# Splitting the next unit's products between the masks of a recurrence

## The chip, the core and the metric

The kernel runs on one core of one Trainium2 chip. The metric is device time in microseconds (us) for one execution of the whole program. The core has a matrix engine (PE, TensorE), a vector engine (DVE), a scalar engine (ACT), a general engine (POOL, GpSimd) and a queue for transfers (SP). Each runs its own list of instructions in order. They meet only at semaphores: an instruction that waits holds up all that stands behind it on its engine.

## The reference, cut to what matters

The program is one step of a two-layer network over 640 tokens (128 of context and 512 latent, in five tiles of 128). The part that the change touches is the gated linear recurrence of the first layer, four heads in two directions:

```
b = jnp.cumsum(logf, axis=2)
decay = jnp.exp(jnp.where(mask, b[:, :, :, None] - b[:, :, None, :], -jnp.inf))
attn = jnp.einsum('bnthk,bnshk,bntshk->bnhts', q, k, decay)
o_intra = jnp.einsum('bnhts,bnshv->bnthv', attn, v)
k_dec = k * jnp.exp(b_last[:, :, None] - b)
S = S * g[..., None] + d          # chunk by chunk
o_inter = jnp.einsum('bnthk,nbhkv->bnthv', q * jnp.exp(b), s_prev)
```

Everything else (projections, attention, a mixture of experts in both layers) is the same text in both kernels.

## The kernel before, in words

`build` runs the program as a row of stages with a barrier after each. `hgrn` is the stage of the recurrence. It works through eight units: unit u is head u // 2 in direction u % 2, over all five tiles of 128 tokens. A triangle of 128x128 pairs of positions is covered by seven levels (halves, quarters, down to single neighbours) and the diagonal, so one tile needs eight 128x128 matmuls on factors that were prepared for each level.

For each unit the engines do this:

- POOL (`differences`, L786, L787, L791) subtracts running sums of the logarithms, 14 instructions for seven levels and one for the edge of a tile.
- ACT (`exps`, L876, L879, L881) takes exponentials of these, in three parts (`PARTS`: levels 0 to 2, 3 and 4, 5 and 6) and two edge pieces. `exp_ready` counts the five.
- DVE (`products`, L813, L814, L818) multiplies the exponentials by q and k: 14 level products and then two edge products of 640 columns each. The buffers for levels and edges exist twice, so the products of unit u+1 can be made while PE still reads those of unit u.
- PE (`pairs(t)`, L923, L925) makes the eight 128x128 results of tile t in two PSUM banks; there are two such pairs of banks for five tiles.
- DVE (`mask(u, t)`, L845, L847) multiplies them by masks out of PSUM and folds eight blocks into four.
- PE multiplies the four folded blocks by the values (L959), and adds the part of the state (L963). This text calls it the output matmuls of tile t.
- Between `mask(u, 0)` and `mask(u, 1)` DVE forms the four states (`states`, L831, L837) from PE's L942. For every second unit DVE adds the two directions at the end (L863, L866).

PE's order within a unit is fixed: pairs 0, transposes (L935), pairs 1, the state matmuls (L942), outputs 0, then pairs 2, outputs 1, pairs 3, outputs 2, pairs 4, outputs 3, outputs 4. Pairs 0 of the next unit come only then, and wait for all 14 level products of that unit (`levels_ready`). Pairs of tile t wait for the mask of tile t-2, whose banks they overwrite. POOL's differences of unit u+2 wait for pairs 4 of unit u, whose buffer they overwrite.

DVE's order before, from the code:

```
                mask(u, 1)
                mask(u, 2)
                if u + 1 < UNITS:
                    products(u + 1)
                mask(u, 3)
                mask(u, 4)
```

Of the kernel before, what the change touches and what calls it, by code (L numbers as in the profile page):

```python
# [700 lines left out]
LEVELS = 7  # L701
# [4 lines left out]
def even_views(s, m):  # L706

    v = Memory()
    PJ = m.arena[:, 0:PJ_WORDS].rearrange("p (c n) -> p c n", n=s.N)
    v.u, v.q, v.z = PJ[:, 8:12], PJ[:, 12:16], PJ[:, 16:24]  # L710
    v.kk = PJ[:, 0:8]
    v.o = m.arena[:, 8 * s.N:12 * s.N].rearrange("p (t h v) -> p t h v", t=s.T, h=s.H)
    v.XE = m.arena[:, XE_AT:XE_AT + XE_WORDS].rearrange("p (c t n) -> p c t n", c=8, t=s.T)
    v.GA = m.arena[:, GA_AT:GA_AT + 2 * GA_WORDS].rearrange("p (b l n) -> p b l n", b=2, l=LEVELS)
    z0 = 16 * s.N
    v.GB = m.arena[:, z0:z0 + 4 * s.N].rearrange("p (b e n) -> p b e n", b=2, e=2)
    z0 += 4 * s.N
    v.S = m.arena[:, z0:z0 + 2 * s.T * P].rearrange("p (d t v) -> p d t v", d=2, t=s.T)
    z0 += 2 * s.T * P
    v.kdT = m.arena[:, z0:z0 + 4 * P].rearrange("p (j k) -> p j k", j=4)  # L720
    v.s0 = m.arena[:, S0_AT:S0_AT + 8 * P].rearrange("p (c v) -> p c v", c=8)
    v.masks = m.shift[:].rearrange("p s (e t) -> p s e t", t=P)
    v.masked = m.scale[:].rearrange("p s (e t) -> p s e t", t=P)
    v.conv_w = m.small[:, 32:44].rearrange("p (j c) -> p j c", j=3)
    v.lb_raw = m.small[:, 48:72].rearrange("p (k c) -> p k c", k=3)
    v.lb, v.oml, v.lb_max = m.small[:, 72:80], m.small[:, 80:88], m.small[:, 88:96]
    v.decay = m.small[:, 96:136].rearrange("p (c t) -> p c t", c=8)
    return v


def hgrn(nc, s, m, a, out, j):
# [8 lines left out]
    v = even_views(s, m)  # L740
    T, N, H = s.T, s.N, s.H
    UNITS = 2 * H
    PARTS = [(0, 3), (3, 5), (5, LEVELS)]
    EXPS = len(PARTS) + 2
# [6 lines left out]
    def of(u):  # L751
        return u // 2, u % 2

    def where(u, piece):

        return (0 if piece == "q" else 1) if of(u)[1] == 0 else (1 if piece == "q" else 0)

    with phase(nc, "chain_v diffs_ready exp_ready decay_ready edges_ready levels_ready kT_full kT_used pair_full "
# [5 lines left out]
        def halves(ap, w):  # L764
            r = ap.rearrange("p t (g w) -> p t g w", w=2 * w)
            return r[:, :, :, 0:w], r[:, :, :, w:2 * w]

        def tiled(ap):
            return ap.rearrange("p (t n) -> p t n", n=P)

        @block.gpsimd
        def _(pool):
            def differences(u):

                h, d = of(u)
                off, b = 1 - d, u % 2
                if u >= 2:
                    pool.wait_ge(S.pair_full, T * (u - 1))
                x = X(u)
                for lv in range(LEVELS):  # L780
                    w = P >> (lv + 1)
                    g = P // (2 * w)
                    left, right = halves(x[:, :, off:off + P], w)
                    gl, gr = halves(tiled(v.GA[:, b, lv]), w)
                    R = x[:, :, w:w + (g - 1) * 2 * w + 1:2 * w].unsqueeze(3).to_broadcast([P, T, g, w])
                    pool.tensor_tensor(gl, R, left, ALU.subtract).then_inc(S.diffs_ready, 1)  # L786
                    pool.tensor_tensor(gr, right, R, ALU.subtract).then_inc(S.diffs_ready, 1)  # L787
                if u >= 2:
                    pool.wait_ge(S.o_full, T * (u - 1))
                last = x[:, :, P:P + 1].to_broadcast([P, T, P])  # L790
                pool.tensor_tensor(tiled(v.GB[:, b, 1]), last, x[:, :, off:off + P], ALU.subtract)\  # L791
                    .then_inc(S.diffs_ready, 1)

            for u in range(UNITS):
                differences(u)

        @block.vector
        def _(dve):
            c = Chain(dve, S.chain_v)

            def products(u):

                h, d = of(u)
                b = u % 2
                q, k = v.q[:, h], v.kk[:, 4 * d + h]
                early, late = (k, q) if d == 0 else (q, k)
                for lv in range(LEVELS):
                    part = [l0 for l0, _ in PARTS]
                    if lv in part:
                        dve.wait_ge(S.exp_ready, EXPS * u + part.index(lv) + 1)  # L810
                    w = P >> (lv + 1)
                    gl, gr = halves(tiled(v.GA[:, b, lv]), w)
                    dve.tensor_tensor(gl, gl, halves(tiled(early), w)[0], ALU.mult).then_inc(S.levels_ready, 1)  # L813
                    dve.tensor_tensor(gr, gr, halves(tiled(late), w)[1], ALU.mult).then_inc(S.levels_ready, 1)  # L814
                dve.wait_ge(S.exp_ready, EXPS * (u + 1))
                for piece, src in (("q", q), ("k", k)):
                    g = v.GB[:, b, where(u, piece)]
                    dve.tensor_tensor(g, g, src, ALU.mult).then_inc(S.edges_ready, 1)  # L818

            def states(u):  # L820

                h, d = of(u)
                if u >= 2:
                    dve.wait_ge(S.o_full, T * (u - 1))
                    dve.wait_ge(S.state_out[d], 16 * (u // 2))
                dve.wait_ge(S.delta_full, u + 1)
                dve.wait_ge(S.decay_ready, 1)
                prev = v.s0[:, 4 * d + h]
                for i, t in enumerate(order[d][:3]):
                    nxt = order[d][i + 1] if i < 2 else (4 if d == 0 else 1)  # L830
                    dve.scalar_tensor_tensor(v.S[:, d, nxt], prev, v.decay[:, 4 * d + h, t:t + 1],  # L831
                                             m.ps[:, 5, i * P:(i + 1) * P], ALU.mult, ALU.add)\
                        .then_inc(S.state_ready, 1)
                    dve.wait_ge(S.state_ready, 4 * u + i + 1)
                    prev = v.S[:, d, nxt]

                dve.tensor_copy(v.S[:, d, 0], m.ps[:, 5, 3 * P:4 * P]).then_inc(S.state_ready, 1)  # L837

            def mask(u, t):
                i = T * u + t  # L840
                dve.wait_ge(S.pair_full, i + 1)
                if i >= 2:
                    dve.wait_ge(S.o_full, i - 1)
                pairs = m.ps[:, 2 * (i % 2):2 * (i % 2) + 2, :].rearrange("p b (e t) -> p (b e) t", t=P)
                c(dve.tensor_tensor(v.masked[:, i % 2], pairs, v.masks[:, of(u)[1]], ALU.mult))  # L845
                lower, upper = v.masked[:, i % 2, 0:FOLD], v.masked[:, i % 2, FOLD:2 * FOLD]
                dve.tensor_tensor(lower, lower, upper, ALU.add).then_inc(S.masked, 1)  # L847

            products(0)
            for u in range(UNITS):  # L850
                h, d = of(u)
                mask(u, 0)
                states(u)
                mask(u, 1)
                mask(u, 2)
                if u + 1 < UNITS:
                    products(u + 1)
                mask(u, 3)
                mask(u, 4)
                if d == 1:  # L860
                    dve.wait_ge(S.o_full, T * (u + 1))
                    dve.wait_ge(S.o_copied, h + 1)
                    dve.tensor_tensor(v.o[:, 1:T, h], v.o[:, 1:T, h],  # L863
                                      m.ps[:, 6, :].rearrange("p (t n) -> p t n", n=P), ALU.add)\
                        .then_inc(S.o_added, 1)
                    dve.tensor_tensor(v.o[:, 0, h], v.o[:, 0, h], m.ps[:, 7, 0:P], ALU.add).then_inc(S.o_added, 1)  # L866
# [1440 lines left out]
```

## Time and profile before

| | |
|---|---|
| three timed runs | 4697.94, 4705.1, 4714.69 us; median 4705.1 us |
| the profiled execution | 4705.65 us, its span 4703.6 us |
| busy in that span | PE 4235.0, DVE 3236.7, POOL 1367.3, ACT 928.1 us |
| the recurrence | from 408 to 616 us of the span |

The span is the time from the first to the last instruction of the profiled execution; the two microseconds beside it lie outside the profiled instructions. A busy time is summed over the whole program, so it says little on a stage of some 200 us. The rows further down are therefore taken from that stage.

### The profile page before, as it was taken

The numbers are of one execution on the slowest core, as the hardware profiler recorded it, in microseconds if no ns is written. First come the engines' busy times: TensorE is split into PE (matmuls) and PEld (weight loads), VectorE is DVE, ScalarE is ACT, GpSimd is POOL, SyncE is SP. The second block draws the span as 40 slices with busy tenths as digits, with TensorE's granted clock in tenths as the row PEclk, the third lists the DMA queues.
The fourth block names the chain that finished last, engine by engine and source line by source line (L and its number), as shares of the span: only waits on it lengthen the run. The fifth ranks groups of instructions, "written<-read, shape, count | busy, mean of one in ns | idle before, by whom it ended". The sixth has DMA issues, their size and how long they took to land. (4 is left out here: it accounts for less than half of the span.)

```text
span 4703.6 us, 42696 instructions
## 1 busy us (share of the span) xinstructions
PE 4235.0 (90%) x14022; PEld 2378.3 (51%) x14022; DVE 3236.7 (69%) x5798; ACT 928.1 (20%) x2006; POOL 1367.3 (29%) x1267
## 2 busy tenths in 40 slices
PE   7997789898999989999979699988899998999997
PEld 2556747555656644444433344754566664444443
DVE  3885746898888866556550554689888886656555
ACT  1112212102534520000010242210244442000000
POOL 0003600242111435445410331023211134445442
PEclk9998889999999999999989599999999999999998
DMA  6650035799988999999960003479998899999995
GB/s 206 206 179 24 4 106 108 208 302 265 256 221 240 335 368 392 384 382 388 384 241 24 21 1 85 96 205 306 265 256 218 250 313 368 392 381 392 383 390 218
DMA packets 590541, 1147.79 MB, mean 244 GB/s; under 512 B 52025, under 2 KB 366521, under 8 KB 584047
## 3 DMA queue, kind: packets, MB, share of 16 engines
q1 hardware_dynamic: 383416, 493.73, 35.4%
q0 software_dynamic: 147456, 536.94, 32.7%
q10 hardware_dynamic: 59448, 114.40, 6.9%
q8 instruction: 113, 1.85, 0.2%
q14 instruction: 108, 0.88, 0.1%
HBM read 1040.74 MB, written 104.14 MB: 243 GB/s over the span
## 5 line engine op out<-in xcount | busy, mean ns | idle before, releaser
L1483 PE MATMUL ps<-hT,arena 128*128 128x384 f32 x4096 | 1376.9, 495 | 118.9 <-DVE arena L1714 118.6
L1483 PEld LDWEIGHTS ps<-hT,arena 128*128 128x128 f32 x4096 | 780.1, 193 | 663.1 <-DVE arena L1714 112.3
L1423 POOL DMA_INDIRECT arena<-in_peer_v,small x512 | 550.8, 1076 | 1443.8 <-DVE mod_shift L1741 1353.9
L1419 POOL DMA_INDIRECT arena<-in_peer_u,small x512 | 593.6, 1159 | 780.4 <-DVE tail L1723 452.0
L1530 PE MATMUL ps<-arena 128*128 128x512 f32 x1536 | 696.2, 615 | 97.9 <-DMA arena<-in_peer_v 97.9
L1530 PE MATMUL ps<-arena,mod_scale 128*128 128x512 f32 x1536 | 664.4, 592 | 0.0
L1741 DVE SCALAR_TENSOR_TENSOR mod_shift<-arena,tail,mod_shift 128x1024 f32<-128x1024 f32 x508 | 651.5, 1282 | 13.9 <-DMA arena<-in_peer_v,small 1.7
L1723 DVE CUSTOM_DVE_ANT_0 arena<-arena,h 128x1024 f32<-128x1024 f32 x512 | 616.6, 1213 | 16.3 <-DMA arena<-in_peer_u,small 13.2
L1530 PEld LDWEIGHTS ps<-arena 128*128 128x128 f32 x1536 | 301.2, 198 | 491.2 <-issue 490.2
L1530 PEld LDWEIGHTS ps<-arena,mod_scale 128*128 128x128 f32 x1536 | 291.8, 190 | 367.4 <-issue 367.4
L1748 DVE TENSOR_TENSOR arena<-arena 128x384 f32<-128x384 f32 x128 | 71.2, 556 | 544.4 <-DMA arena<-act_rows 544.4
L1714 DVE STREAM_TRANSPOSE arena<-arena 128x1024 f32<-128x1024 f32 x256 | 317.7, 1241 | 167.1 <-PE ps L1483 110.5
L1559 ACT ACTIVATE arena<-ps 128x384 f32<-128x384 f32 x256 | 125.8, 491 | 969.3 <-PE ps L1483 968.8
L1462 PE MATMUL ps<-hT,arena 128*128 128x256 f32 (+1 forms) x1024 | 287.2, 434 | 0.1
L1599 ACT ACTIVATE tail<-tail 128x8 f32<-128x8 f32 x64 | 13.3, 207 | 1345.1 <-DVE tail L1723 1340.6
L1578 ACT ACTIVATE arena<-arena,h 128x128 f32<-128x128 f32 x768 | 234.9, 388 | 48.0 <-ACT arena L1559 35.1
L1462 PEld LDWEIGHTS ps<-hT,arena 128*128 128x128 f32 x1024 | 190.7, 191 | 71.7 <-DMA arena<-in_peer_w_q 0.3
L578 PE MATMUL ps<-hT,arena 128*128 128x512 f32 x384 | 199.4, 601 | 2.2 <-PEq L70 2.2
L1500 PEld LDWEIGHTS ps<-arena,mod_scale 128*128 128x128 f32 x1536 | 186.3, 192 | 26.3 <-issue 1.7
L786 POOL TENSOR_TENSOR arena<-arena 128x320 f32<-128x320 f32 x56 | 65.1, 1162 | 456.8 <-POOLq L70 405.0
L1588 ACT ACTIVATE arena<-ps 128x512 f32<-128x512 f32 x192 | 185.4, 1062 | 17.3 <-PE ps L1500 17.3
L1500 PE MATMUL ps<-arena,mod_scale 128*128 128x128 f32 x1536 | 187.1, 275 | 0.2 <-ACT arena L1588 0.2
(279 smaller groups left out, 3996.7 us busy)
## 6 DMA issues: line engine op xcount, KB each, us to landing
arena<-in_peer_u SPq DMA_DIRECT2D x1024, 128.0 KB, 5.6
arena<-in_peer_v SPq DMA_DIRECT2D x128, 1024.0 KB, 12.4
act_rows<-arena ACTq DMA_DIRECT2D x256, 192.0 KB, 5.3
gate_rows<-arena ACTq DMA_DIRECT2D x48, 1024.0 KB, 8.0
arena<-gate_rows SPq DMA_DIRECT2D x32, 1536.0 KB, 40.6
arena<-in_w_mod SPq DMA_DIRECT2D x72, 512.0 KB, 3.8
arena<-in_peer_w_q SPq DMA_DIRECT2D x64, 512.0 KB, 11.7
arena<-act_rows SPq DMA_DIRECT2D x32, 768.0 KB, 20.0
```

Source lines behind the costliest of these rows:

```text
L578: pe.matmul(m.ps[:, b, :], lhsT, m.hT[:, k, 0:512], start=first, stop=end)
L1419: pool.indirect_dma_start(u_rows[:, p % U_ROWS], None, u_table, at).then_inc(m.u_landed[p % U_ROWS], 16)
L1423: pool.indirect_dma_start(v_rows[:, p % V_ROWS], None, v_table, at).then_inc(m.v_landed[p % V_ROWS], 16)
L1462: mm = pe.matmul(m.ps[:, c % 2, 0:end - first], w[:, k, c % 4 * P:(c % 4 + 1) * P], m.hT[:, k, first:end], start=(k == 0), stop=(k == KD - 1))
L1483: mm = pe.matmul(m.ps[:, i % 4, 0:ND], u_turned[:, i % 2, k], m.hT[:, k, N0:N], start=(k == 0), stop=(k == KD - 1))
L1500: mm = pe.matmul(m.ps[:, 6 + half, c * P:(c + 1) * P], hot_j[:, n % 2, tok], hot_i[:, n % 2, tok], start=True, stop=True)
L1530: mm = pe.matmul(m.ps[:, o, :], w_in[k // ABLOCK % 2][:, k % ABLOCK, t * P:(t + 1) * P], v_in[v % V_SLOTS][:, k % VBLOCK, half * 512:(half ...
L1578: e = nc.scalar.activation(one, one, ACT.Copy, scale=chosen[:, 2, at:at + 1])
L1588: nc.scalar.activation(gates[:, g % 2, :, at:at + 4].rearrange("p i t -> p t i"), m.ps[:, 6 + half, :].rearrange("p (t i) -> p t i", t=4), ...
L1714: dve.transpose(u_turned[:, i % 2].rearrange("p c (m a) -> p m c a", m=4), u_raw[:, i % U_SLOTS].rearrange("p m (c b) -> p m c b", b=32)). ...
L1723: dve.tensor_tensor_reduce(row, row, m.h[:, p // P], 1.0, 0.0, ALU.mult, ALU.add, dots[:, half % 2, j:j + 1]).then_inc(S.dotted, 1)
L1741: dve.scalar_tensor_tensor(y, row, by, y, ALU.mult, ALU.add).then_inc(S.dve_added, 1)
```

## The change

DVE takes the next unit's level products in three calls, one for each of ACT's three parts, and puts them behind masks 1, 2 and 3 in place of all behind mask 2. The edge products become a function of their own, behind the third call. No instruction is added or left out, and those of the other engines stand in the same order.

```diff
-            def products(u):
+            def products(u, part):
 
                 h, d = of(u)
                 b = u % 2
                 q, k = v.q[:, h], v.kk[:, 4 * d + h]
                 early, late = (k, q) if d == 0 else (q, k)
-                for lv in range(LEVELS):
-                    part = [l0 for l0, _ in PARTS]
-                    if lv in part:
-                        dve.wait_ge(S.exp_ready, EXPS * u + part.index(lv) + 1)
+                dve.wait_ge(S.exp_ready, EXPS * u + part + 1)
+                for lv in range(*PARTS[part]):
                     w = P >> (lv + 1)
...
+            def edges(u):
+                h, d = of(u)
+                b = u % 2
+                q, k = v.q[:, h], v.kk[:, 4 * d + h]
                 dve.wait_ge(S.exp_ready, EXPS * (u + 1))
...
-            products(0)
+            for part in range(len(PARTS)):
+                products(0, part)
+            edges(0)
             for u in range(UNITS):
                 h, d = of(u)
                 mask(u, 0)
                 states(u)
-                mask(u, 1)
-                mask(u, 2)
+                for part in range(len(PARTS)):
+                    mask(u, part + 1)
+                    if u + 1 < UNITS:
+                        products(u + 1, part)
                 if u + 1 < UNITS:
-                    products(u + 1)
-                mask(u, 3)
+                    edges(u + 1)
                 mask(u, 4)
```

On DVE, from mask 1 of unit 0 on, the program before has these rows. L845 and L847 are a mask; the rows with shapes 5x64, 10x32 and so on are level products, level 0 first.

```order
L845 TENSOR_TENSOR mod_scale<-ps,mod_shift 128x1024
L847 TENSOR_TENSOR mod_scale<-mod_scale 128x512
L845 TENSOR_TENSOR mod_scale<-ps,mod_shift 128x1024
L847 TENSOR_TENSOR mod_scale<-mod_scale 128x512
L813 TENSOR_TENSOR arena<-arena 128x5x64
L814 TENSOR_TENSOR arena<-arena 128x5x64
L813 TENSOR_TENSOR arena<-arena 128x10x32
L814 TENSOR_TENSOR arena<-arena 128x10x32
```

The changed program has these rows on DVE at the same place, where L848 and L850 are a mask and L811 and L812 the level products:

```order
L848 TENSOR_TENSOR mod_scale<-ps,mod_shift 128x1024
L850 TENSOR_TENSOR mod_scale<-mod_scale 128x512
L811 TENSOR_TENSOR arena<-arena 128x5x64
L812 TENSOR_TENSOR arena<-arena 128x5x64
L811 TENSOR_TENSOR arena<-arena 128x10x32
L812 TENSOR_TENSOR arena<-arena 128x10x32
L811 TENSOR_TENSOR arena<-arena 128x20x16
L812 TENSOR_TENSOR arena<-arena 128x20x16
L848 TENSOR_TENSOR mod_scale<-ps,mod_shift 128x1024
L850 TENSOR_TENSOR mod_scale<-mod_scale 128x512
```

Six products moved ahead of mask 2.

Further on in unit 0, from the last level on, DVE had the edge products (L818), masks 3 and 4, and then mask 0 of unit 1 with the states behind it:

```order
L813 TENSOR_TENSOR arena<-arena 128x320
L814 TENSOR_TENSOR arena<-arena 128x320
L818 TENSOR_TENSOR arena<-arena 128x640 x2
L845 TENSOR_TENSOR mod_scale<-ps,mod_shift 128x1024
L847 TENSOR_TENSOR mod_scale<-mod_scale 128x512
L845 TENSOR_TENSOR mod_scale<-ps,mod_shift 128x1024
L847 TENSOR_TENSOR mod_scale<-mod_scale 128x512
L845 TENSOR_TENSOR mod_scale<-ps,mod_shift 128x1024
L847 TENSOR_TENSOR mod_scale<-mod_scale 128x512
L831 SCALAR_TENSOR_TENSOR arena<-arena,small,ps 128x128 x3
```

The changed program has there, with L821 for the edge products and L834 for the states:

```order
L848 TENSOR_TENSOR mod_scale<-ps,mod_shift 128x1024
L850 TENSOR_TENSOR mod_scale<-mod_scale 128x512
L811 TENSOR_TENSOR arena<-arena 128x160x2
L812 TENSOR_TENSOR arena<-arena 128x160x2
L811 TENSOR_TENSOR arena<-arena 128x320
L812 TENSOR_TENSOR arena<-arena 128x320
L821 TENSOR_TENSOR arena<-arena 128x640 x2
L848 TENSOR_TENSOR mod_scale<-ps,mod_shift 128x1024
L850 TENSOR_TENSOR mod_scale<-mod_scale 128x512
L848 TENSOR_TENSOR mod_scale<-ps,mod_shift 128x1024
L850 TENSOR_TENSOR mod_scale<-mod_scale 128x512
L834 SCALAR_TENSOR_TENSOR arena<-arena,small,ps 128x128 x3
```

Mask 3 moved ahead of the last four level products and the edges; only mask 4 of the unit is left behind them.

## Rows read from the trace of the kernel before

**Rows 1.** Busy time by engine from 408 to 616 us; last: PE clock, DMA share, GB/s.

```profile
408.00:616.00 208.00, 144.58 (x1120) 141.34 (x1120) 155.31 (x248) 51.83 (x58) 116.84 (x120) 0.84 0.01 3
```

**Rows 2.** Who waited for whom, 405 to 620 us: total us, times, longest.

```profile
PE ps L959 <- DVE mod_scale L847: 40.8, 16, 4.7
DVE mod_scale L845 <- PE ps L925: 23.9, 10, 4.6
```

**Rows 3.** DVE's timeline: mask 0 of unit 0 and of unit 7.

```profile
431.86 1.22 DVE L845 TENSOR_TENSOR mod_scale<-ps,mod_shift 128x1024 f32<-128x1024 f32 x1 [1.17 <-PE ps L925]
...
597.40 1.22 DVE L845 TENSOR_TENSOR mod_scale<-ps,mod_shift 128x1024 f32<-128x1024 f32 x1 [4.63 <-PE ps L925]
```

**Rows 4.** DVE's timeline through unit 4: start, duration, instruction.

```profile
525.77 1.22 DVE L845 TENSOR_TENSOR mod_scale<-ps,mod_shift 128x1024 f32<-128x1024 f32 x1 [0.90 <-PE ps L925]
...
529.05 1.11 DVE L831 SCALAR_TENSOR_TENSOR arena<-arena,small,ps 128x128 f32<-128x128 f32 x3 [1.16 <-PE ps L942]
...
531.66 0.69 DVE L847 TENSOR_TENSOR mod_scale<-mod_scale 128x512 f32<-128x512 f32 x1
532.27 1.22 DVE L845 TENSOR_TENSOR mod_scale<-ps,mod_shift 128x1024 f32<-128x1024 f32 x1
...
534.12 0.48 DVE L813 TENSOR_TENSOR arena<-arena 128x320 f32<-128x320 f32 x1
...
539.75 1.55 DVE L818 TENSOR_TENSOR arena<-arena 128x640 f32<-128x640 f32 x2
541.23 1.21 DVE L845 TENSOR_TENSOR mod_scale<-ps,mod_shift 128x1024 f32<-128x1024 f32 x1
542.47 0.69 DVE L847 TENSOR_TENSOR mod_scale<-mod_scale 128x512 f32<-128x512 f32 x1
...
544.33 0.69 DVE L847 TENSOR_TENSOR mod_scale<-mod_scale 128x512 f32<-128x512 f32 x1
549.64 1.23 DVE L845 TENSOR_TENSOR mod_scale<-ps,mod_shift 128x1024 f32<-128x1024 f32 x1 [4.61 <-PE ps L925]
```

**Rows 5.** PE's timeline in the same unit.

```profile
532.40 1.16 PE L959 MATMUL ps<-h,mod_scale 128*128 128x128 f32 x8 [0.87 <-DVE mod_scale L847]
...
533.62 1.73 PE L923 MATMUL ps<-arena 128*128 128x128 f32 x14
...
535.41 1.06 PE L959 MATMUL ps<-h,mod_scale 128*128 128x128 f32 x8
...
543.22 2.08 PE L959 MATMUL ps<-h,mod_scale 128*128 128x128 f32 x8 [4.75 <-DVE mod_scale L847]
...
545.51 1.91 PE L959 MATMUL ps<-h,mod_scale 128*128 128x128 f32 x8
...
547.64 1.73 PE L923 MATMUL ps<-arena 128*128 128x128 f32 x14
```

**Rows 6.** Busy time and PE clock in short stretches (columns as rows 1).

```profile
543.20:547.60 4.40, 4.38 (x20) 4.38 (x21) 1.79 (x2) 0.00 (x0) 4.40 (x6) 0.50 0.00 0
...
531.40:532.40 1.00, 0.13 (x2) 0.00 (x1) 0.96 (x3) 0.66 (x2) 0.00 (x0) 1.00 0.20 59
...
449.14:452.00 2.86, 2.86 (x13) 2.86 (x14) 1.78 (x2) 0.00 (x0) 2.86 (x4) 0.50 0.00 0
```

**Rows 7.** POOL's timeline: first and last difference of unit 6.

```profile
538.55 3.33 POOL L786 TENSOR_TENSOR arena<-arena 128x320 f32<-128x320 f32 x1 [8.87 <-PE ps L925]
...
552.32 1.25 POOL L791 TENSOR_TENSOR arena<-arena 128x640 f32<-128x640 f32 x1
```

**Rows 8.** DVE's and POOL's timelines in the products of unit 0.

```profile
417.19 1.00 DVE L814 TENSOR_TENSOR arena<-arena 128x320 f32<-128x320 f32 x1
418.11 1.00 DVE L813 TENSOR_TENSOR arena<-arena 128x320 f32<-128x320 f32 x1
...
416.88 0.96 POOL L787 TENSOR_TENSOR arena<-arena 128x320 f32<-128x320 f32 x1
```

**Rows 9.** ACT's timeline: the last exponential for unit 5.

```profile
531.34 0.72 ACT L881 ACTIVATE arena<-arena 128x640 f32<-128x640 f32 x1
```

## The prediction

> **What bounds the kernel now.** The change touches only the recurrence, so the page gives way to views of that stretch. The first is the busy time by stretch [rows 1]. In 208 us PE is busy for 144.58 and DVE for 155.31; neither is full, nothing moves by DMA, and the mean PE clock is 0.84. So two engines wait for each other in turn, and the second view asks who waits for whom [rows 2]. PE waits for DVE's folded masks for 40.8 us in 16 waits, none over 4.7 us, and DVE waits for PE's pairs for 23.9 us in 10 waits, none over 4.6. Both waits of about 4.7 us come once a unit. Mask 0 of unit 0 starts at 431.86 us and that of unit 7 at 597.40 [rows 3], so seven units take 165.54 us, 23.65 each.
>
> The timelines of unit 4 show where both waits stand. DVE runs from mask 0 at 525.77 to the end of mask 4's fold at 544.33 + 0.69 = 545.02 [rows 4]. In these 19.25 us it waits once, 1.16 us for the state matmuls. Then it waits 4.61 us, to 549.64. PE meanwhile has nothing to do while DVE makes products (534.12 to 541.23, 7.11 us) and mask 3 (its fold ends at 542.47 + 0.69 = 543.16): it is idle for 4.75 us and starts outputs 3 at 543.22 [rows 5]. Then come outputs 4 at 545.51 and pairs 0 of unit 5 at 547.64, and only these let DVE go on, 2.00 us after their start. The path of a unit is thus DVE's 19.25 us and, behind mask 4, what PE still has to do.
>
> The third view is the clock. It was 1.00 from 531.40 to 532.40 and 0.50, which is 1.2 GHz, from 543.20 to 547.60 [rows 6]: PE came out of the idle stretch at half rate and stayed there for 4.4 us of work. One unit's outputs take 1.22 us at full clock (532.40 to 533.62) and 2.29 here (543.22 to 545.51) [rows 5]. In the first unit the slow stretch was 2.86 us [rows 6].
>
> **What the change does.** It removes and adds nothing: 14 level products and two edge products per unit keep their shapes, and seven units have them. What moves is where they stand on DVE. Level products cost 0.40 each: 14 of them from 534.12 to 539.75 are 5.63 us, and the edges to 541.23 are 1.48 [rows 4]. DVE's 19.25 us stay 19.25 if every mask finds its pairs done. I check that from the start of mask 0, in unit 4's own times:
>
> - Mask 1 ends and part one would start at 532.27. Its exponentials: even the last edge piece of unit 5 ends at 531.34 + 0.72 = 532.06 [rows 9], so no piece waits for ACT. Six products are 2.41 us; mask 2 starts at 534.68.
> - Mask 2 needs pairs 2, which stand ahead of outputs 1 and were done by 532.40. It takes 1.85 (532.27 to 534.12), to 536.53.
> - Outputs 2 start then: 1.22, then pairs 4 for 1.79 (533.62 to 535.41) [rows 5], done at about 539.6. Part two is four products, 1.61: mask 3 starts at 538.14. Pairs 3 follow outputs 1 and end at 535.41. No wait.
> - Mask 3's fold ends at 540.07, outputs 3 start. Part three and the edges are 1.61 + 1.48, so mask 4 starts at 543.08 and its fold ends at 545.02, where it ended before. Pairs 4 have been done since 539.6.
>
> So DVE's path is as long as it was, and outputs 3 fall out of what PE has to do behind it. They run at about 540.1 to 541.4, under the products. PE then idles for 3.7 us instead of 4.75, and starts outputs 4 at 545.08. What is left is 1.22 for them and 2.00 for pairs 0 and the release.
>
> - *At full clock* mask 0 of unit 5 starts at 545.08 + 1.22 + 2.00 = 548.30, 1.34 us sooner. Seven units: 9.4 us gained.
> - *With the drop* the slow stretch loses half its length. Before, much of it lay under mask 4; now all of it is exposed. At 2.86 us it costs 1.43 and mask 0 starts at 549.73, 0.09 later; at 4.40 it costs 2.20 and 550.50, 0.86 later. Seven units: 0.6 to 6.0 us lost.
>
> I take the drop. The idle stretch shrinks by a quarter only, it is several times the 0.87 us gap that left the clock at 1.00 (531.40 to 532.40 [rows 6]), and PE has two more small gaps just ahead of it (before outputs 2 about 1.1 us, before outputs 3 about 0.5). In the middle of the two bounds that is 3.3 us lost.
>
> One thing more moves: POOL. In unit 4 its first difference is issued at 538.55 and lasts 3.33 us, ending at 541.88, though the last, of twice the size, takes 1.25: it stood behind DVE's unbroken products and got in when mask 3's multiplication out of PSUM began at 541.23 [rows 7, 4]. Its last ends at 553.57, 12.3 us after the edges. Now the edges end one mask later, at about 543.1, so POOL ends at about 555.4, or 0.5 less for one fold fewer in its way. Mask 1's fold of the next unit, 5.89 us behind mask 0 (531.66 against 525.77), comes at 555.6 to 556.4 with the drop: clear of POOL. At full clock it would come at 554.19 and wait up to 1.2 us. ACT's exponentials end a little later for that, but part one is due only 6.5 us after mask 0 and the edges 15.8, so that costs nothing.
>
> **The sum.** 4705.65 (the profiled execution) + 3.3 = 4709.0. That execution lies 0.55 above the median of three, so the median should move to 4708.4.
>
> **Rivals.**
> - *A: the drop stays, little changes.* As above, 0.6 to 6.0 us lost: 4705.7 to 4711.1. Chance 0.70.
> - *B: PE stays fast.* For it: the idle stretch is a us shorter, and work before it is spread better. Against it: both slow stretches shown follow a long idle one, the mean clock of 0.84 [rows 1] says that most units have one, and POOL's last difference then meets mask 1's fold. Between 9.4 us (POOL clear) and 1.0 (it takes 1.2 back each time): 4695.7 to 4704.1. Chance 0.18.
> - *C: DVE and POOL alternate.* In unit 0, where POOL was at work when DVE began, each product took its turn: 0.92 apart instead of 0.40, and POOL's differences are as stretched [rows 8]. If POOL's first difference of a unit gets in ahead of part three, four products and two edges pay 0.53 each, 3.2 us a unit, 22 us in all: 4727; if all 16 were caught, 59 us. It decides if POOL's start, the end of pairs 4, comes ahead of mask 3's fold. By the schedule above pairs 4 end at 539.6 and the fold starts at 538.14 + 1.24 = 539.38; once DVE runs two SBUF operands without a break, the 3.33 us row says that POOL waits. The margin is 0.2 to 0.5 us. Chance 0.06. The Trainium skill (SBUF — State Buffer, "Who interferes with whom" and "SBUF: two separate sides") has the shared port pair as an exclusive lock that goes for a whole instruction to whichever starts first; taken instruction by instruction it would let POOL in after one product here. The traced 3.33 us do not agree with that for an unbroken run of products, while the turns in unit 0 do.
> - *D: the whole wait of 4.61 us goes.* That would be 32 us, 4673. Against it: outputs 4 and pairs 0 stand behind mask 4 in PE's order, and take 3 us at full clock. Chance 0.02.
>
> The remaining 0.04 is for what no row shows.
>
> **The numbers.** A change of less than 0.3%, 14 us, is about what a measurement of this kernel cannot tell from none; the three runs alone span 17 us. To pass it the change must give or take 2.0 us a unit, more than A or B can. So within 0.3% holds A and B less a little for scatter: 0.86. Slower by more: C and scatter, 0.08. Faster by more: D and scatter on top of B's best, 0.06. The range takes in A and B and the scatter of the medians on both sides, but not C's 4727: 4694 to 4720.
>
> **What would show it.** In the profile after, the products of a unit stand in three groups of 6, 4 and 4 at 0.40 each; DVE's longest wait, for pairs 0, stays at 4.5 to 5.5 us (A) or falls to about 3.3 (B). PE's wait ahead of outputs 4 is about 3.7 us, with the clock at 0.50 behind it (A) or 1.00 (B). POOL's first difference of a unit is still over 2 us long. Mask 0 to mask 0 is 23.7 to 24.5 us (A). I am wrong if products of units 1 to 7 take 0.9 us (C), if a mask in the middle of a unit waits for its pairs, or if the time between masks 0 falls below 22.5 us.

## The result and the profile after

| | before | after |
|---|---|---|
| median of 8 runs each | 4699.8 us | 4727.31 us |
| lowest to highest | 4691.49 to 4714.69 us | 4723.18 to 4734.32 us |
| the profiled execution | 4705.65 us | 4727.97 us |

The changed kernel is slower: 1.0052 times the time before, 95% interval 1.0039 to 1.0065. The time is outside the predicted range, and it is the price of rival C.

The loss is in the recurrence. DVE's timeline of the kernel after, at mask 0 of unit 0, of unit 6 and of unit 7:

```profile
432.68 1.23 DVE L848 TENSOR_TENSOR mod_scale<-ps,mod_shift 128x1024 f32<-128x1024 f32 x1 [0.96 <-PE ps L931]
...
597.43 1.23 DVE L848 TENSOR_TENSOR mod_scale<-ps,mod_shift 128x1024 f32<-128x1024 f32 x1 [1.38 <-PE ps L931]
621.44 1.22 DVE L848 TENSOR_TENSOR mod_scale<-ps,mod_shift 128x1024 f32<-128x1024 f32 x1 [4.75 <-PE ps L931]
```

Seven units take 621.44 - 432.68 = 188.76 us, where before they took 165.54 [rows 3]: 23.2 us more. The profiled executions differ by 22.3. Unit 6 alone is about what it was: 24.01 us here, against 23.88 before (573.52 to 597.40). Unit 6 is the only one of the seven in which POOL has no differences to make, since those of unit u+2 are made during unit u and there is no unit 8.

DVE's timeline of the kernel after through unit 3, from mask 0 to mask 0:

```profile
515.33 1.22 DVE L848 TENSOR_TENSOR mod_scale<-ps,mod_shift 128x1024 f32<-128x1024 f32 x1 [5.02 <-PE ps L931]
...
521.83 0.48 DVE L811 TENSOR_TENSOR arena<-arena 128x320 f32<-128x320 f32 x1
...
528.96 0.69 DVE L850 TENSOR_TENSOR mod_scale<-mod_scale 128x512 f32<-128x512 f32 x1
529.57 1.01 DVE L811 TENSOR_TENSOR arena<-arena 128x320 f32<-128x320 f32 x1
530.51 1.01 DVE L812 TENSOR_TENSOR arena<-arena 128x320 f32<-128x320 f32 x1
...
533.31 2.63 DVE L821 TENSOR_TENSOR arena<-arena 128x640 f32<-128x640 f32 x2
535.86 1.21 DVE L848 TENSOR_TENSOR mod_scale<-ps,mod_shift 128x1024 f32<-128x1024 f32 x1
537.11 0.70 DVE L850 TENSOR_TENSOR mod_scale<-mod_scale 128x512 f32<-128x512 f32 x1
542.74 1.22 DVE L848 TENSOR_TENSOR mod_scale<-ps,mod_shift 128x1024 f32<-128x1024 f32 x1 [1.45 <-PE ps L931]
```

Parts one and two run as before (their rows last 0.48 and start 0.40 apart, since neighbours overlap a little). The four products of part three start 0.93 apart and take 533.31 - 529.57 = 3.74 us, where four took 1.61; the edges take 535.86 - 533.31 = 2.55 in place of 1.48 [rows 4]. That is 2.13 + 1.07 = 3.2 us in a unit. POOL's timeline at the same time shows why:

```profile
529.49 0.75 POOL L786 TENSOR_TENSOR arena<-arena 128x320 f32<-128x320 f32 x1 [13.94 <-PE ps L931]
530.20 0.97 POOL L787 TENSOR_TENSOR arena<-arena 128x320 f32<-128x320 f32 x1
...
535.22 1.34 POOL L786 TENSOR_TENSOR arena<-arena 128x320 f32<-128x320 f32 x1
```

The first difference starts 0.08 us ahead of part three's first product and lasts 0.75, where an undisturbed one lasts 0.72 (seen further down), so it got in at once; before, it lasted 3.33 us [rows 7]. From then on the two engines take turns, as they did in unit 0 [rows 8], until mask 4 reads PSUM. PE's timeline shows what that does to the end of the unit:

```profile
529.02 0.39 PE L931 MATMUL ps<-arena 128*128 128x128 f32 x2
529.71 1.16 PE L965 MATMUL ps<-h,mod_scale 128*128 128x128 f32 x8 [0.30 <-DVE mod_scale L850]
...
537.86 2.08 PE L965 MATMUL ps<-h,mod_scale 128*128 128x128 f32 x8 [6.77 <-DVE mod_scale L850]
```

Pairs 4 end at 529.41 and let POOL go at 529.49. Outputs 3 now run at 529.71, under the products, as the prediction had it, but outputs 4 start after 6.77 us of idleness, where 3.7 was forecast. Busy time and clock in the short stretches around that (columns as rows 1), and the sum of the waits from 408 to 640 us, a window that holds the recurrence of the longer kernel:

```profile
535.00:537.80 2.80, 0.00 (x0) 0.00 (x0) 2.77 (x3) 0.00 (x0) 2.80 (x4) 0.50 0.00 0
537.90:541.90 4.00, 4.00 (x21) 4.00 (x22) 0.89 (x2) 0.00 (x0) 4.00 (x7) 0.56 0.00 0
```

```profile
PE ps L965 <- DVE mod_scale L850: 61.6, 30, 6.8
DVE mod_scale L848 <- PE ps L931: 27.9, 10, 5.4
```

PE came out at the lower clock (0.50 of full, 1.2 GHz), as before. Its waits for masks rose from 40.8 to 61.6 us, DVE's for pairs from 23.9 to 27.9 [rows 2].

### The profile page after: what moved, and what is told of

It reads as the page before. It is cut to its first block and busy times, and to the rows that moved or that the text cites. A ratio compares the mean times of both kernels' runs of the same rounds, so it can differ in the third digit from the quotient of the medians.

```text
span 4726.0 us, 42696 instructions
## 1 busy us (share of the span) xinstructions
PE 4231.9 (90%) x14022; PEld 2374.7 (50%) x14022; DVE 3254.6 (69%) x5798; ACT 927.8 (20%) x2006; POOL 1355.7 (29%) x1267
## 5 line engine op out<-in xcount | busy, mean ns | idle before, releaser
L786 POOL TENSOR_TENSOR arena<-arena 128x320 f32<-128x320 f32 x56 | 52.3, 934 | 485.8 <-POOLq L70 406.0
```

## The experiments

The theory after the result: POOL and DVE take turns at SBUF, which both read and write; POOL's first difference of a unit gets in because it asks at the start of a run of products, and the turns cost 3.2 us in each of six units. Rivals: part three is slow for another reason than POOL; or POOL would get in wherever it asks, so that the place of the split is not what matters. The experiments take POOL away from part three, then move its asking through a run of products, and then ask what the rest of the schedule is worth. Ages of a run below are counted from its first product.

**POOL held back until the edges are done** (in `differences`, on the changed kernel):

```diff
                     pool.wait_ge(S.pair_full, T * (u - 1))
+                    pool.wait_ge(S.edges_ready, 2 * u)
```

> The changed kernel, with one wait more on POOL: its differences of unit u+2 start only when DVE has finished the edge products of unit u+1. Theory (port): the 27 us lost are mostly the turns that part three and the edges take with POOL, 3.2 us in each of seven units, 22 us in all. With POOL held back they run at 0.40 us each again and the time comes to within 6 us of before (ratio 0.999 to 1.0015). Rival (order): the loss lies in the split itself, in outputs 4 and pairs 0 that are exposed at half clock; then POOL's start changes nothing and the ratio stays at 1.004 to 1.006.

Measured 4704.13 us, ratio to before 1.0004 (0.9993 to 1.0015), as expected. Its timeline, DVE and POOL:

```profile
546.06 0.48 DVE L812 TENSOR_TENSOR arena<-arena 128x320 f32<-128x320 f32 x1
...
547.67 1.56 DVE L822 TENSOR_TENSOR arena<-arena 128x640 f32<-128x640 f32 x2
...
549.37 0.72 POOL L787 TENSOR_TENSOR arena<-arena 128x320 f32<-128x320 f32 x1 [13.89 <-DVE arena L822]
...
556.21 1.22 DVE L849 TENSOR_TENSOR mod_scale<-ps,mod_shift 128x1024 f32<-128x1024 f32 x1 [4.89 <-PE ps L932]
557.47 1.29 DVE L851 TENSOR_TENSOR mod_scale<-mod_scale 128x512 f32<-128x512 f32 x1
```

Part three is back at 0.40 and the edges at 1.47 for two. So the turns are most of the loss, and in the medians nothing of it is left that is clear of scatter. In the trace something is: its seven units take 172.17 us, 16.6 less than in the changed kernel and still 6.6 more than before, which the interval, up to 1.0015 or 7 us, does not rule out. These 6.6 us are not the split's alone, for POOL now ends later and meets the next unit: the fold of mask 0 takes 1.29 us at 557.47 in place of 0.69.

**POOL let go in the middle of part three**, when 11 of the 14 products are done:

```diff
                     pool.wait_ge(S.pair_full, T * (u - 1))
+                    pool.wait_ge(S.levels_ready, 2 * LEVELS * (u - 1) + 11)
```

> The changed kernel, with POOL held back only until the first of the four products of part three is done, so that it asks in the middle of an unbroken run, as it did before the change. Theory (a run of DVE instructions that has begun unopposed holds POOL off to its end): POOL's first difference lasts over 2 us, the last three products stay at 0.40 us and the edges at 1.5 us for both, the ratio is that of the run with POOL behind the edges, 0.999 to 1.0015. Rival (the two take turns after each instruction, whoever asked first): the second or third product and the edges are stretched to 0.93 us and 1.3 us each, and at least 2 of the 3.2 us per unit stay: ratio 1.003 to 1.005.

Measured 4728.33 us, ratio 1.0056 (1.0037 to 1.0075). The run of products began at 527.02:

```profile
527.65 0.84 POOL L787 TENSOR_TENSOR arena<-arena 128x320 f32<-128x320 f32 x1 [13.90 <-DVE arena L812]
527.83 1.02 DVE L812 TENSOR_TENSOR arena<-arena 128x320 f32<-128x320 f32 x1
...
529.70 2.62 DVE L822 TENSOR_TENSOR arena<-arena 128x640 f32<-128x640 f32 x2
```

A miss: the rival of turns held, though its ratio was put at 1.003 to 1.005. POOL asked 0.63 us into the run, in the middle of a product, and was in after that product. That a run of DVE keeps POOL out from its first instruction on is wrong.

**Two pieces in place of three**, parts two and three together behind mask 2, the edges there too, and mask 3 behind these:

```diff
-                for part in range(len(PARTS)):
-                    mask(u, part + 1)
-                    if u + 1 < UNITS:
-                        products(u + 1, part)
+                mask(u, 1)
                 if u + 1 < UNITS:
+                    products(u + 1, 0)
+                mask(u, 2)
+                if u + 1 < UNITS:
+                    products(u + 1, 1)
+                    products(u + 1, 2)
                     edges(u + 1)
+                mask(u, 3)
                 mask(u, 4)
```

> The changed kernel with the products in two pieces: part one behind mask 1, parts two and three with the edges behind mask 2, masks 3 and 4 behind these as before the change. Pairs 4 then end, and POOL asks, about 3.1 us into an unbroken run of 4.7 us. Theory (port): no turns are taken, products at 0.40 us, and outputs 3 are behind the products as before, so the time is that of before: ratio 0.999 to 1.001. Rival (order): a split costs by itself, for the pieces put PE's clock down or break DVE's run; then a part of the loss is seen here, ratio over 1.002.

Measured 4696.99 us, ratio 0.9995 (0.9986 to 1.0003).

```profile
513.73 0.48 DVE L811 TENSOR_TENSOR arena<-arena 128x320 f32<-128x320 f32 x1
...
516.95 1.55 DVE L821 TENSOR_TENSOR arena<-arena 128x640 f32<-128x640 f32 x2
...
517.12 1.97 POOL L786 TENSOR_TENSOR arena<-arena 128x320 f32<-128x320 f32 x1 [10.07 <-PE ps L934]
```

POOL asks 3.39 us into the run, in the first of two edge products, and is not let in between the two: it gets in when mask 3 begins at 518.42. No turns, and no difference to before. So this split is harmless; what costs in the change is that the last piece starts just as POOL asks.

**The whole run behind mask 3**, in the program before (one run):

```diff
                 mask(u, 2)
+                mask(u, 3)
                 if u + 1 < UNITS:
                     products(u + 1)
-                mask(u, 3)
```

> The kernel before with all products and the edges behind mask 3. POOL then asks some 1.5 us into an unbroken run of 14 products, far from its end. Theory (queue): DVE has handed on a few products more than it has finished, and POOL gets in behind those, not behind the whole run; it waits 1 to 2 us, and the rest of the run, eight products or more and the edges, is stretched to 0.93 us each: 5 to 6 us a unit, 4730 to 4745 us. Rival 1 (a run holds the port to its end): POOL's first difference lasts over 5 us and all products take 0.40 us. Rival 2 (POOL gets in at the next instruction whenever it asks): the first difference lasts under 1.1 us.

Measured 4756.36 us. The products are unsplit here, yet POOL, which asks 1.08 us in (the first product is at 509.28), gets in as soon as the product that is running, the third, is over:

```profile
510.36 0.79 POOL L786 TENSOR_TENSOR arena<-arena 128x320 f32<-128x320 f32 x1 [14.74 <-PE ps L925]
510.49 1.01 DVE L814 TENSOR_TENSOR arena<-arena 128x320 f32<-128x320 f32 x1
...
520.87 2.59 DVE L818 TENSOR_TENSOR arena<-arena 128x640 f32<-128x640 f32 x2
```

The wait of 1 to 2 us that I expected did not come; the rival held. From there all 11 products and the edges pay.

**The program before, with POOL let go later**, at 12 products of 14:

```diff
+                    pool.wait_ge(S.levels_ready, 2 * LEVELS * (u - 1) + 12)
```

> The kernel before, with POOL held back a little: it asks when the twelfth of the 14 products is done, that is over 5 us into DVE's unbroken run and some 0.2 us into a product, where before it asked 4.4 us into the run and in the same hundredth of a microsecond in which a product started. Theory (queue: late in a long run DVE has handed on all that is left of it, and POOL gets in behind that): the last product and the edges stay at 0.40 and 1.5 us for two, POOL's first difference lasts over 2 us, the time is that of before, ratio 0.999 to 1.001. Rival (moment: what counts is how far the instruction is that DVE is on; a request with its start is held off to the end of the run, one 0.2 us later gets in next): the last product and both edges are stretched, 1.5 us a unit, ratio 1.0015 to 1.003.

Measured 4703.15 us, ratio 1.0002 (0.9989 to 1.0015).

```profile
511.63 0.48 DVE L814 TENSOR_TENSOR arena<-arena 128x320 f32<-128x320 f32 x1
...
516.68 2.71 POOL L787 TENSOR_TENSOR arena<-arena 128x320 f32<-128x320 f32 x1 [9.53 <-DVE arena L815]
```

In the program before, POOL asks just as a product starts (DVE's timeline of unit 4 has one at 538.55, POOL's its difference [rows 7]). Here it asks 0.23 us into one, 5.05 us into the run, as in the middle of part three above, and is held all the same. Where in an instruction POOL asks does not decide; how old the run is can. Nor is it DVE's own check of ACT's semaphore at the start of part three that makes a run young: in the program before part three starts 4.03 us into the run, POOL asks 0.40 us behind that, and is held, while at 0.63 us behind the start of a part three that has a mask ahead of it, it got in.

**The run behind mask 3 again, with POOL let go later**, at 6 products (one run):

```diff
+                    pool.wait_ge(S.levels_ready, 2 * LEVELS * (u - 1) + 6)
```

> All products and the edges behind mask 3, and POOL held back until the sixth of the 14 products is done, so that it asks some 2.6 us into DVE's run; so far it got in at once at 0.6 and 1.5 us and was held off to the end at 3.4 us and later. Theory (the age of the run decides, through what DVE has handed on ahead of what it is executing): between the two, POOL's first difference lasts longer than 0.9 us but DVE's run is opened before its end, or it is held off to the end, over 4 us, with every product at 0.40. Rival (only the place in the run's end counts: in all runs that held POOL off, what was left of the run was under 4 us): six products and both edges are left here, 4.7 us, and POOL gets in at the next instruction, its first difference under 0.9 us, the products behind it at 0.93.

Measured 4718.5 us, against 4756.36 for the same order on DVE without this wait.

```profile
522.96 0.48 DVE L814 TENSOR_TENSOR arena<-arena 128x320 f32<-128x320 f32 x1
...
525.59 5.13 POOL L787 TENSOR_TENSOR arena<-arena 128x320 f32<-128x320 f32 x1 [10.59 <-DVE arena L815]
...
528.59 1.55 DVE L819 TENSOR_TENSOR arena<-arena 128x640 f32<-128x640 f32 x2
```

POOL comes 2.63 us into the run and is out for the rest of it, so that its difference lasts 5.13 us, though it comes earlier in the run than in the program before (4.43). The rival, that only what is left of the run counts, falls: 4.47 us were left here, and it was held; in the middle of part three about 2.5 us were left at the undisturbed rate, and it got in. The same run of DVE, on the same place, keeps POOL out or not, by how old it is. Nor does it matter whom POOL waited for: a product of DVE let it go both here, where it was held, and at 0.63 us above, where it got in, and PE's pairs 4 let it go both in the program before, where it was held, and at 1.08, where it got in.

**A small write ahead of the first difference** (on the changed kernel, one unused column), to let DVE's first product begin first:

```diff
+                    pool.memset(m.small[:, 200:201], 0.0)
```

> The changed kernel with a tiny memset of an unused column on POOL ahead of the first difference of a unit, so that POOL asks about 0.1 us later: with the start of the first product of part three or just behind it, no longer 0.08 us ahead of it. Theory (queue): DVE's run is as young as it was, POOL gets in at the next instruction, and the ratio stays at 1.004 to 1.006. Rival (moment): POOL's first difference is held off to the end of the edges, over 3 us, products at 0.40, and 22 us come back: ratio 0.999 to 1.0015.

Measured 4726.69 us, ratio 1.0059 (1.0038 to 1.0081). It did not tell what it was meant to: the difference came later but still 0.04 us ahead of the product.

```profile
503.42 0.72 POOL L787 TENSOR_TENSOR arena<-arena 128x320 f32<-128x320 f32 x1
503.46 1.03 DVE L812 TENSOR_TENSOR arena<-arena 128x320 f32<-128x320 f32 x1
```

**The clock held up in the program before**: 18 matmuls of the identity, whose results nothing uses, in the gap ahead of outputs 3.

```diff
+                    if t == 3 and u + 1 < UNITS:
+                        for _ in range(18):
+                            pe.matmul(m.ps[:, 4, 0:P], m.ident[:], m.ident[:], start=True, stop=True)
                     pe.wait_ge(S.masked, i + 1)
```

> The kernel before, with 18 matmuls on the identity into a PSUM bank that holds nothing needed, put on PE where it waits for mask 3, so that it is not idle there; they change no result. Theory (clock): PE stays at full clock, outputs 4 and pairs 0 take 3.2 us behind mask 4 in place of 4.6, a unit takes 22.5 us in place of 23.9 and the time falls by 9 us: ratio 0.998. The order before the change then reaches what the prediction had for the changed order at full clock, for at full clock outputs 3 are hidden under mask 4. Rival: the extra matmuls end later than mask 3 or PE is not what holds DVE, and the time stays or rises.

Measured 4691.22 us, ratio 0.9983 (0.9974 to 0.9993). PE's timeline and then the clock from 512.40 to 522.00 us:

```profile
512.46 4.18 PE L951 MATMUL ps<-ident 128*128 128x128 f32 x36
517.37 1.16 PE L962 MATMUL ps<-h,mod_scale 128*128 128x128 f32 x8 [0.73 <-DVE mod_scale L847]
```

```profile
512.40:522.00 9.60, 8.40 (x73) 8.02 (x72) 7.59 (x12) 0.00 (x0) 9.29 (x9) 1.00 0.00 0
```

Outputs 3 take 1.16 where they took 2.08, and a unit 22.52 us (499.92 to 522.43, 544.95, 567.47), 1.3 less than before.

**The clock held up in the changed kernel**, with POOL behind the edges as in the first experiment, and 14 such matmuls ahead of outputs 4.

```diff
                     pool.wait_ge(S.pair_full, T * (u - 1))
+                    pool.wait_ge(S.edges_ready, 2 * u)
...
+                    if t == 4 and u + 1 < UNITS:
+                        for _ in range(14):
+                            pe.matmul(m.ps[:, 4, 0:P], m.ident[:], m.ident[:], start=True, stop=True)
```

> The changed kernel with POOL behind the edges, and 14 matmuls on the identity, which change no result, on PE ahead of outputs 4, so that PE is not idle there. Theory (clock): of what the split with POOL held back still costs against the order before, about 1 us a unit, the half clock over outputs 4 and pairs 0 is the larger part, and a unit falls from 24.7 us to 22.4 plus up to 1.2 us for POOL's last difference in the way of a fold: ratio 0.996 to 0.999, no better than the order before with the same trick (0.9983). Rival: what remains is DVE and POOL on the port alone, and the matmuls change nothing: ratio 1.000 to 1.001.

Measured 4699.74 us, ratio 1.0001 (0.9991 to 1.001): a miss. A unit takes 23.34 to 23.37 us (502.82 to 526.19, 549.53), not 22.5, since POOL's later differences now reach the fold of mask 1 of the next unit:

```profile
531.55 1.25 POOL L792 TENSOR_TENSOR arena<-arena 128x640 f32<-128x640 f32 x1
...
532.08 1.28 DVE L851 TENSOR_TENSOR mod_scale<-mod_scale 128x512 f32<-128x512 f32 x1
```

The ratio is the rival's, but not its reason, that the matmuls change nothing: outputs 4 take 1.16 us here (2.08 in the changed kernel), and seven units 164.02 against 172.17 without them. The medians do not show these 8 us; the profiled execution was the fastest of the ten. With POOL held back, then, the order before is the better one at full clock: 0.9983 against 1.0001.

**Pairs 0 of the next unit ahead of outputs 4**, with DVE's order of before; the join of the two directions on DVE, and ACT's copy for it, move behind mask 0 of the next unit. PE's loop ends with these lines, where `deltas` are the transposes and the state matmuls:

```diff
+                pairs(u, T - 1)
+                if u + 1 < UNITS:
+                    deltas(u + 1)
+                outputs(u, T - 2)
+                if u + 1 < UNITS:
+                    pairs(u + 1, 0)
+                outputs(u, T - 1)
```

> The order of DVE before the change, with PE's order altered instead: the transposes and state matmuls of the next unit ahead of outputs 3, and pairs 0 of the next unit ahead of outputs 4; the sum of the two directions (L863, L866) and ACT's copy for it go behind mask 0 of the next unit. Theory: DVE's waits for pairs 0 (4.6 us) and for the state matmuls (1.2 us) are what a unit can still lose; with them mostly gone a unit takes 20 to 21.5 us in place of 23.9 and the time falls by 15 to 25 us: ratio 0.995 to 0.997. Rival: POOL and DVE on the shared port, or PE at half clock, take most of it back: ratio 0.998 to 1.000.

Measured 4696.53 us, ratio 0.9989 (0.9978 to 1.0): a miss. DVE still waits 3.2 to 4.7 us for pairs 0, in the unit shown 3.30, where PE is at the lower clock (0.57 from 520.90 to 522.40).

```profile
524.60 1.22 DVE L845 TENSOR_TENSOR mod_scale<-ps,mod_shift 128x1024 f32<-128x1024 f32 x1 [3.30 <-PE ps L928]
```

**The same in the changed kernel**, with POOL behind the edges:

```diff
+                outputs(u, T - 2)
+                if u + 1 < UNITS:
+                    pairs(u + 1, 0)
+                    deltas(u + 1)
+                outputs(u, T - 1)
```

> The changed order of DVE with POOL behind the edges, and PE's pairs 0, transposes and state matmuls of the next unit ahead of outputs 4. Theory: now the split has a use, for pairs 0 can run while DVE makes the edges and mask 4, and mask 0 follows mask 4 at once; a unit takes 20 to 22 us, ratio 0.995 to 0.998, but POOL, which starts later than in the order before, meets more of the next unit's folds and products, so no faster than the same idea without the split. Rival: the split gives another 1 us a unit over the same idea without it.

Measured 4691.33 us, ratio 0.9987 (0.9978 to 0.9997): a miss, and in the medians not to be told from the same without the split (0.9989). DVE has next to no wait for pairs 0 left, but POOL's late differences now take turns with part one of the next unit, and PE idles for 4.24 us:

```profile
526.23 1.00 DVE L812 TENSOR_TENSOR arena<-arena 128x320 f32<-128x320 f32 x1
...
533.79 1.16 PE L967 MATMUL ps<-h,mod_scale 128*128 128x128 f32 x8 [4.24 <-DVE mod_scale L851]
```

**Pairs 0 ahead, and the clock held up**: the order of PE of two experiments above, on the program before, with 12 identity matmuls ahead of `deltas(u + 1)` (the edit is shown against that experiment).

```diff
                 pairs(u, T - 1)
                 if u + 1 < UNITS:
+                    for _ in range(12):
+                        pe.matmul(m.ps[:, 4, 0:P], m.ident[:], m.ident[:], start=True, stop=True)
+                if u + 1 < UNITS:
                     deltas(u + 1)
```

> The order of DVE before the change, PE's transposes, state matmuls and pairs 0 of the next unit ahead as in the run without the extra matmuls, and 12 matmuls on the identity, which change no result, where PE waits for the edges. Theory (clock): without them PE ran the state matmuls and outputs 3 at half clock and DVE still waited 3.3 us for pairs 0; with them that wait falls to about 1.6 us, a unit takes 20.5 to 21 us in place of 22, ratio 0.995 to 0.997. Rival: the clock drops in spite of them, or POOL on the port sets a unit's length: ratio 0.998 to 0.999, as without them.

Measured 4677.95 us, ratio 0.9956 (0.9938 to 0.9973): faster than both kernels. Seven units take 150.01 us (432.34 to 582.35). The clock is 1.00 from 513.00 to 518.30, and DVE's wait falls to 1.77 us. POOL asks 3.95 us into the run shown, its first difference lasts 3.82, and there are no turns:

```profile
509.76 3.82 POOL L786 TENSOR_TENSOR arena<-arena 128x320 f32<-128x320 f32 x1 [4.42 <-PE ps L928]
...
518.50 1.23 DVE L845 TENSOR_TENSOR mod_scale<-ps,mod_shift 128x1024 f32<-128x1024 f32 x1 [1.77 <-PE ps L928]
```

## Why the prediction was wrong

**The schedule was right.** No mask in the middle of a unit waits for its pairs, parts one and two cost 0.40 a product, and outputs 3 fall under the products. Pairs 4 were to end 0.2 us behind the start of mask 3's fold; they end 0.45 behind it (529.41 against 528.96).

**The term of the sum was right where it stands alone.** With the drop of the clock a unit was to lose 0.09 to 0.86 us. Unit 6, with no POOL in it, lost 0.13: PE idled 3.56 us ahead of its outputs 4 (3.7 was forecast), and the clock behind was 0.50 from 616.74 to 619.00. In the other units what is left beside the turns is (23.2 - 6 x 3.2 - 0.13) / 6, about 0.6 each. With POOL held back the seven units take 172.17 us, 6.6 more than before and a little over the 6.0 of rival A, and the medians of the whole do not differ measurably.

**The step that failed is the test in rival C**, which let the sum put the turns of POOL and DVE at nothing: "once DVE runs two SBUF operands without a break, the 3.33 us row says that POOL waits. The margin is 0.2 to 0.5 us." That row [rows 7] is from a POOL that asked 4.43 us into a run of products (538.55 against 534.12 [rows 4]). It says nothing on a POOL that asks as a run begins, and that is what the change makes: part three is a new run, and POOL asks 0.08 us ahead of its first product. By the prediction's own test it should have been held, for mask 3's fold, the first instruction of two SBUF operands, had begun 0.53 us before (529.49 against 528.96); its difference lasted 0.75 all the same, and the turns cost 3.2 us in each of six units. The experiments on POOL's asking show that at up to 1.08 us into a run it still gets in, and at 2.63 it does not. So there was no margin of 0.2 to 0.5 us on the safe side; POOL would have had to come some 1.2 to 2.7 us later, an estimate from these two ages. The row that was nearest was the other one, the turns of unit 0 [rows 8], and the chance of 0.06 gave it too little. What stands ahead of the prediction, that the engines meet only at semaphores, does not hold for these two: they take turns at SBUF where neither waits for a semaphore.

**The price in C was right, its count was not.** 3.2 us a unit was worked out from 0.53 for each of six instructions; measured 3.2. C took seven units for 22 us; POOL works in six, 19.2 us, and the 4.0 us that are left, of A's kind as far as unit 6 tells, make up the 23.2. C's 4727 was also counted from 4705, where the median of eight runs before is 4699.8; the medians differ by 27.5 us, the profiled executions by 22.3. That C's 4727 fits the median of 4727.31 is thus in good part luck.

**The rule that was weighed.** The Trainium skill (SBUF — State Buffer, "SBUF: two separate sides") gives the shared pair of ports to whichever engine starts first, for the whole of its instruction. I set it aside for a long run of products. The turns here, at 0.93 us each, agree with it; the 3.33 us of the program before and the 5.13 us of the run behind mask 3 do not. Neither the rule nor my reading of the row covers both.

**Rival B** fell with the clock: 0.50 and 0.56 behind the idle stretch of 6.77 us, and 0.50 behind unit 6's of 3.56. Its lower end is what the changed kernel at full clock shows: 596.34 - 432.32 = 164.02 us for seven units, 1.5 less than before, where B's bounds were 9.4 and 1.0, and POOL's last difference takes the gain back at mask 1's fold, as B had feared.

## What to carry to other kernels

Before you cut an unbroken run of two-operand VectorE work into pieces, look up where GpSimd asks for SBUF: a run that was 2.63 us old or more kept it out here, and a new piece that starts just as it asks invites turns for the rest of the piece: VectorE's products 0.93 us apart in place of 0.40, GpSimd's differences 0.97 us long in place of 0.72. A row that shows an engine waiting holds for the moment in which it asked; before it is used for another place, compare how far into the other engine's run that is. And in an exchange of two engines, work that fills an idle stretch of PE and keeps its clock (0.9983), together with taking the next unit's first matmuls ahead (0.9956), gave what shuffling VectorE's work could not.

## What the runs showed of the hardware

What decides whether POOL gets in between DVE's products is how long DVE's run has lasted when POOL asks. The table holds nine kernels with six such moments each, read from DVE's and POOL's timelines; the first difference, undisturbed, lasts 0.72 us.

| kernel | POOL asks, us into the run | its first difference lasts | DVE's products behind it |
|---|---|---|---|
| after | -0.08 to -0.07 | 0.74 to 0.75 | 0.92 to 0.95 apart |
| POOL at 11 products | 0.63 to 0.92 | 0.84 to 0.95 | 0.92 to 0.94 apart |
| run behind mask 3 | 1.08 | 0.79 | 0.92 to 1.00 apart |
| run behind mask 3, POOL at 6 products | 2.63 to 2.93 | 4.83 to 5.13 | 0.40 apart |
| two pieces | 3.38 to 3.39 | 1.96 to 1.97 | edges, 1.47 for two |
| pairs ahead, cold and warm | 3.94 to 4.44 | 3.33 to 3.82 | 0.40 apart |
| before | 4.43 | 3.33 | 0.40 apart |
| before, POOL at 12 products | 5.05 to 5.35 | 2.42 to 2.71 | 0.40 apart |

In the lower five rows POOL gets in only when DVE turns to PSUM, up to eight products and two edges later. Between 1.08 and 2.63 us nothing was tried, and what makes the difference inside the chip is not shown: that DVE has by then handed on instructions ahead of their turn would fit, but no run looks at it. The runs tell ages in time only; the count of products, some three against seven, goes with it.
